# Gates on the exponentials in rows (GpSimd), three attention branches summed feature-major in one PSUM bank

## The diff under test

POOL multiplies each row of exponentials, in place, by the reciprocal of its sum (a power of -1) and its gate, once per group, before PE turns it; "turn" waits for this. DVE scales the compressed weights in rows ("c_scale"), which are then turned and split in two parts. The products of the s group, the w group and the compressed branch of one tile and key/value head add up in bank 7. One "join" per such pair brings the even and odd heads to their partitions (two ACT copies, two DVE additions), and POOL multiplies the result into yT. "back", "out", the copy of the bank per group and the additions on POOL are gone. The queries for the next tile are prepared on POOL in two halves between its groups.

```diff
@@ attention_steps
         steps.append(("values", (j, b)))
-        if b == key_cols(kind, i)[0] // P - 1:
-            steps.append(("copy_o", j))
-            soon.append([1 if i == 0 and g == 0 else 2, ("back", j)])
-            if kind == "w":
-                if g == KVH - 1:
-                    soon.append([4, ("out", i)])
+        if last and kind == "w":
+            steps.append(("join", (i, g)))
@@ POOL
+            def scale_group(n):
+                kind, i, h = units[n]
+                b, h0 = (1 if kind == "s" else 2), h + 1 - HPG
+                pool.wait_ge(probs_ready, n + 1)
+                pool.tensor_tensor(u_coef, sums[:, i % 2, b, h0:h + 1], minus_one[:, :].to_broadcast([P, HPG]),
+                                   ALU.pow).then_inc(pool_chain, 1)
+                rms_chain[0] += 1
+                pool.wait_ge(pool_chain, rms_chain[0])
+                for c in range(HPG):
+                    buf = probs[kind][:, c, 0:key_cols(kind, i)[0]]
+                    at = b * HEADS + h0 + c
+                    e = pool.tensor_scalar(buf, buf, u_coef[:, c:c + 1], gates[:, i, at:at + 1], ALU.mult, ALU.mult)
+                e.then_inc(p_scaled, 1)
+            def gate_y(i, g):
...
+                pool.wait_ge(o_added, jj + 1)
+                y = yT[:, 2 * g:2 * g + 2, tok(i)]
+                pool.tensor_tensor(y, y, o_sum[jj % 2], ALU.mult).then_inc(y_gated, 1)
@@ ACT
-                elif what == "copy_o":
...
-                    nc.scalar.copy(o_T[n % 2][:, :], ps[:, 7, :]).then_inc(o_copied, 1)
+                elif what == "join":
...
+                    nc.scalar.copy(o_half[0:HD], even_odd(ps[HD:P, 7, :])[:, 0])
+                    nc.scalar.copy(o_half[HD:P], even_odd(ps[0:HD, 7, :])[:, 1]).then_inc(o_copied, 1)
@@ PE
                 elif what == "c_values":
-                    pe.wait_ge(bank_empty, bank_use["c_turn", n] + 1)
-                    mm(ps[:, 4 + k % 3, :], probT_c, vc_bd[:, :, :, :].rearrange("p g h d -> p (g h d)"),
-                       True, True).then_inc(turned, 1)
+                    i, g = n
+                    pe.wait_ge(bank_empty, bank_use["c_turn", i] + 1)
+                    for c in range(HPG):
+                        for part in range(2):
+                            m = mm(ps[:, 7, c * P:(c + 1) * P], vc_hl[:, g, c, :], pc_hl[:, part, :], False, False)
+                    m.then_inc(c_done, 1)
                 elif what == "turn":
...
-                    pe.wait_ge(probs_ready, last_unit(j) + 1)
+                    pe.wait_ge(p_scaled, j + 1)
@@ PE values
-                    if b == 0 and j >= 1:
-                        pe.wait_ge(o_copied, j)
+                    if b == 0 and kind == "s":
+                        pe.wait_ge(o_added, 2 * i + g)
...
-                elif what == "back":
...
-                elif what == "out":
@@ DVE
-                elif what == "back":
...
-                    v.tensor_tensor(gated[b].rearrange("p c a d -> p c (a d)"),
-                                    bank.rearrange("p (c x) -> p c x", c=HPG),
-                                    spread(coef[:, 1 + b, hs], 2 * HD), ALU.mult).then_inc(bank_empty, 1)
-                elif what == "out":
...
+                elif what == "join":
...
+                    v.tensor_tensor(o_sum[jj % 2][0:HD], even_odd(ps[0:HD, 7, :])[:, 0], o_half[0:HD], ALU.add)
+                    v.tensor_tensor(o_sum[jj % 2][HD:P], even_odd(ps[HD:P, 7, :])[:, 1], o_half[HD:P], ALU.add
+                                    ).then_inc(o_added, 1)
```

More of the change, by code:

```diff
@@ L139, in attention_steps @@
     steps = [("split_q", 0)] + [("scores", n) for n in range(1 + HPG)]
-    soon = [[2, ("c_turn", 0)], [3, ("c_values", 0)]]
+    soon = [[1, ("c_scale", 0)], [2, ("c_turn", 0)]]
     unit = 1 + HPG
@@ L153, in values @@
         kind, i, g = GROUPS[j]
+        last = b == key_cols(kind, i)[0] // P - 1
+        if last and kind == "w":
+            steps.append(("c_values", (i, g)))
         steps.append(("values", (j, b)))
-        if b == key_cols(kind, i)[0] // P - 1:
-            steps.append(("copy_o", j))
-            soon.append([1 if i == 0 and g == 0 else 2, ("back", j)])
-            if kind == "w":
-                if g == KVH - 1:
-                    soon.append([4, ("out", i)])
+        if last and kind == "w":
+            steps.append(("join", (i, g)))
     for j, (kind, i, g) in enumerate(GROUPS):
@@ L168, in attention_steps @@
         if j % 4 == 3 and i + 1 < PT:
-            soon += [[nk + 4, ("c_turn", i + 1)], [nk + 6, ("c_values", i + 1)]]
+            soon += [[nk + 2, ("c_scale", i + 1)], [nk + 4, ("c_turn", i + 1)]]
         if j % 4 == 1 and i + 1 < PT:
@@ L220, in with_first_tile @@
         out += [x, *after.get(x, [])]
[L221 to L226, removed]
+    at = out.index(("join", (PT - 1, KVH - 1)))
+    out[at + 1:at + 1] = [("out_first", k) for k in range(2 * KC)] + [("woa_lo", k) for k in range(2, KC)]
     return out
@@ L256, in bank_uses @@
     return {x: k for k, x in enumerate(x for x in steps
-                                       if x[0] in ("c_turn", "c_values", "turn", "back", "out"))}
+                                       if x[0] in ("c_turn", "turn"))}
 FM_A = ([("q", j, "dve") for j in range(4)]
@@ L359, in build @@
         ident_r = placed("ident_r", AT_Q + 6 * TOK + P, [P, P], F32R)[:, :]
-        probT_c = view(region_q, 6 * TOK + TILES * P, P)
+        pc_hl = placed("pc_hl", AT_Q + 6 * TOK + 2 * P, [P, 2, P], F32R)
+        o_sum = [view(region_q, 6 * TOK + 4 * P + j * 2 * P, 2, P) for j in range(2)]
         pages = view(region_y, 0, 2 * HALF, 512)
@@ L430, in build @@
         kc_bd = sb("kc_bd", [P, KVH, NB])
-        vc_bd = sb("vc_bd", [P, KVH, HPG, HD])
+        sb("vc_parts", [P, KVH * HPG * 2 * HD])
+        vc_hl = nc.alloc_sbuf_tensor_at("vc_hl", [P, KVH, HPG, 2 * HD], F32R, offset=nc.sbuf_base - 4 * KVH * HPG * 2 * HD)
         gates = sb("gates", [P, TILES, NG])
@@ L448, in build @@
         acc = sb("acc", [P, 512])
-        acc_c = view(region_q, 6 * TOK + TILES * P + P, 512)
         parts = sb("parts", [P, D])
@@ L452, in build @@
         rest_a = parts
-        o_T = [part_sb, part_2]
-        gated_w = sb("gated_w", [P, HPG, 2, HD])
-        gated = [view(region_q, 6 * TOK + 2 * P, HPG, 2, HD), gated_w[:, :, :, :]]
+        o_half = part_sb[:, 0:2 * P].rearrange("p (c q) -> p c q", c=2)
+        u_coef = sb("u_coef", [P, HPG])[:, :]
+        minus_one = sb("minus_one", [P, 1])
         k_new = sb("k_new", [P, 2, NS])
@@ L549, in build @@
         q_lo = sem("q_lo")
-        acc_part = sem("acc_part")
-        acc_s = sem("acc_s")
+        c_scaled = sem("c_scaled")
+        pc_hi = sem("pc_hi")
+        c_done = sem("c_done")
+        p_scaled = sem("p_scaled")
         p_hi = sem("p_hi")
@@ L560, in build @@
         o_copied = sem("o_copied")
-        acc_ready = sem("acc_ready")
+        o_added = sem("o_added")
+        y_gated = sem("y_gated")
         pages_in = [sem("pages_in0"), sem("pages_in1")]
@@ L587, in build @@
         x1_sent = [sem(f"x1_sent{j}") for j in range(3)]
-        x1_in = [sem(f"x1_in{j}") for j in range(3)]
         h1_hi = sem("h1_hi")
@@ L630, in build, with even_odd @@
         nth_turn = {x[1]: f for f, x in enumerate(turn_order)}
+        def even_odd(ap):
+            return ap.rearrange("p (c x q) -> p x c q", x=2, q=P)
         def spread(ap, n, axis=2):
@@ L900, in reload_x1 @@
                 rs = LATE_SAMPLES[i]
-                sp.dma_start(x1_again[i % 3][0:rows(rs), :], x1_dram[tok(rs), :]).then_inc(x1_in[i % 3], 16)
+                sp.dma_start(x1_again[i % 3][0:rows(rs), :], x1_dram[tok(rs), :]).then_inc(xa_in[i % 3], 16)
             sp.wait_ge(pc_done, len(order_c))
@@ L940, in _ @@
             pool.memset(lc[:, :, :], 0.0).then_inc(zeroed, 1)
+            pool.memset(minus_one[:, :], -1.0).then_inc(zeroed, 1)
             pool.memset(kc_bd[:, :, :], 0.0).then_inc(zeroed, 1)
@@ L1012, in _ @@
                            ).then_inc(vn_out, 16)
-            pool.wait_ge(zeroed, 10)
+            pool.wait_ge(zeroed, 11)
             for kind, t in ((0, wc_k), (1, wc_v)):
@@ L1044, in _, with repeat_q @@
             pool.wait_ge(q_zero, 2)
-            def repeat_q(n):
-                if n >= 2:
+            def repeat_q(n, g):
+                if n >= 2 and g == 0:
                     pool.wait_ge(scores_done, 17 * (n - 1))
-                if n == 0:
+                if n + g == 0:
                     pool.wait_ge(fm_dve, counts["dve"])
@@ L1052, in repeat_q @@
                     pool.wait_ge(k_lo, 4)
[L1053 to L1063, removed]
+                gp, other = slice(g * HD, (g + 1) * HD), slice((1 - g) * HD, (2 - g) * HD)
+                hs = slice(g * HPG, (g + 1) * HPG)
+                pool.tensor_copy(q_hh[gp, n % 2, hs, :], qT[gp, :, tok(n)]).then_inc(q_dup, 1)
+                pool.wait_ge(q_dup, 4 * n + 2 * g + 1)
```

(119 more changed lines are left out.)

## The computation

```python
# 8 query heads, 2 key/value heads, head_dim 64; three branches per head
oc  = softmax(q kc + bias) @ vc        # compressed blocks of 64 keys (at most 16)
osl = softmax(q ks + bias) @ vs        # selected blocks: here every causal key
ow  = softmax(q kw + bias) @ vw        # window of 512 keys
g = sigmoid(g_logit + b_gate)          # one gate per token, branch and head
o = g[:, :, 0] * oc + g[:, :, 1] * osl + g[:, :, 2] * ow
y_nsa = o * silu(z_nsa)
```

## The kernel as it stood

| | |
|---|---|
| time, median of 3 | 1105.69 us (1104.64 to 1107.15) |
| profiled execution: its time, its span | 1104.79 us, 1103.0 us |
| busy in the span: PE, DVE, ACT, POOL | 93%, 55%, 41%, 19% |
| chain that ended last, share of PE, DVE, ACT, POOL | 74%, 12%, 6%, 1% |
| 600 to 620 us (attention, tile 6 to 7), busy of 20.00 us: PE, DVE, ACT, POOL | 18.72, 16.96, 14.30, 2.91 |
| granted TensorE clock from 440 to 660 us | 1.00 |

### Its profile

The page is one execution under the profiler, slowest core; times in us unless marked ns, Lnnn a source line. Parts: engine busy times, 40 slices in busy tenths (PEclk is TensorE's granted clock), DMA queues, the critical chain, the costliest instruction groups (busy, mean ns, idle before and its releaser), DMA issues.

```text
span 1103.0 us, 15274 instructions
## 1 busy us (share of the span) xinstructions
PE 1030.6 (93%) x5833; PEld 896.1 (81%) x5833; DVE 602.3 (55%) x1164; ACT 451.2 (41%) x762; POOL 213.2 (19%) x297
## 2 busy tenths in 40 slices
PE   6999999979999976899999898999999999999997
PEld 5889879979999965677777776887888999998884
DVE  5544222232235255888888876444778655564213
ACT  5340110120121354777677672323276655563101
POOL 2210569000000313532331113001021001100000
PEclk9999999989999968999999999999999999999998
DMA  8661024105110500000000121322311111031222
GB/s 272 175 215 44 20 83 100 39 20 153 39 39 20 172 0 1 1 1 1 1 1 2 44 110 58 112 81 98 103 39 39 41 44 46 24 153 64 95 81 81
DMA packets 64566, 74.79 MB, mean 68 GB/s; under 512 B 13665, under 2 KB 48529, under 8 KB 64494
## 3 DMA queue, kind: packets, MB, share of 16 engines
q1 hardware_dynamic: 61902, 70.75, 20.5%
q0 software_dynamic: 2496, 3.04, 0.9%
q10 hardware_dynamic: 96, 0.03, 0.0%
HBM read 62.17 MB, written 16.34 MB: 71 GB/s over the span
## 4 chain that ended last, share of the span: by engine, by line
PE 74%; DVE 12%; ACT 6%; issue 5%; DMA 2%; POOL 1%; DVEq 0%; SPq 0%; ACTq 0%; POOLq 0%
PE ps L1459 68%; PE ps L1463 6%; DVE region_w L2381 3%; DMA region_w<-in_w_in_a 2%; ACT p_hl L1301 2%; ACT region_w L1293 2%; DVE p_hl L2406 1%; DVE region_w L2507 1%; DVE region_w L2509 1%; ACT w_fm_hl L1202 0%; ACT parts L1309 0%; DVE w_fm_hl L2123 0%; DVE gated_w L2417 0%; DVE region_w L2526 0%; DMA region_w<-in_x_prompt 0%
## 5 line engine op out<-in xcount | busy, mean ns | idle before, releaser
L1459 PE MATMUL ps<-hT_hi,w_fm_hl 128*128 128x352 f32 x768 | 155.2, 331 | 1.5 <-DVE region_w L2131 1.5
L1459 PE MATMUL ps<-h1T_hi,w_c_hl 128*128 128x352 f32 x768 | 149.9, 328 | 2.6 <-DVE h1T_lo L2437 1.5
L1459 PEld LDWEIGHTS ps<-h1T_hi,w_c_hl 128*128 128x128 f32 x768 | 129.0, 190 | 4.8 <-ACT region_w L1419 1.7
L1459 PEld LDWEIGHTS ps<-hT_hi,w_fm_hl 128*128 128x128 f32 x768 | 128.8, 192 | 3.4 <-issue 3.2
L1463 PE MATMUL ps<-ident,region_w 128*128 128x128 f32 (+1 forms) x696 | 108.1, 281 | 12.5 <-ACT region_w L1293 6.9
L1463 PEld LDWEIGHTS ps<-ident,region_w 128*128 128x128 f32 (+1 forms) x696 | 87.0, 145 | 37.7 <-DVE p_hl L2406 6.8
L2406 DVE TENSOR_TENSOR p_hl<-ps,p_hl 128x512 fp32r<-128x512 f32 x132 | 90.9, 689 | 46.3 <-ACT p_hl L1301 45.2
L1459 PE MATMUL ps<-p_hl,v_hl 128*128 128x512 f32 x264 | 95.7, 444 | 12.2 <-DVE p_hl L2406 8.7
L1301 ACT CAST p_hl<-ps 128x512 fp32r<-128x512 f32 x132 | 77.5, 587 | 70.8 <-PE ps L1463 69.7
L1293 ACT ACTIVATE region_w<-region_w,negm 128x640 f32<-128x640 f32 (+7 forms) x128 | 94.1, 737 | 5.3 <-DVE negm L2381 4.2
L2381 DVE CUSTOM_DVE_ANT_0 region_w<-ps,region_w 128x640 f32<-128x640 f32 (+7 forms) x128 | 88.5, 700 | 5.3 <-PE ps L1459 4.8
(11 more groups left out here) (341 smaller groups left out, 1804.1 us busy)
## 6 DMA issues: line engine op xcount, KB each, us to landing
region_w<-in_x_prompt SPq DMA_DIRECT2D x16, 512.0 KB, 4.0
region_w<-in_w_in_c SPq DMA_DIRECT2D x16, 512.0 KB, 3.9
region_w<-in_w_in_a SPq DMA_DIRECT2D x12, 512.0 KB, 3.9
rel_rows_dram<-rel_line_dram SPq DMA_DIRECT2D x8, 576.0 KB, 13.3
region_y<-in_w_in_a SPq DMA_DIRECT2D x8, 512.0 KB, 5.7
region_y<-in_cache_nsa SPq DMA_DIRECT2D x16, 256.0 KB, 2.9
region_w<-rel_rows_dram SPq DMA_DIRECT2D x16, 256.0 KB, 5.3
region_w<-in_w_out_a SPq DMA_DIRECT2D x2, 2048.0 KB, 7.5
```

Of the source, the lines that this page charges most:

```text
L1459: return nc.tensor.matmul(out, l, r, start=start, stop=stop, skip_group_check=True)
```

## On the chip

The kernel now needs 11.8% more time.

The changed kernel takes 1235.76 us (median of 5 runs, 1233.25 to 1236.47) against 1105.69 us: a ratio of 1.1179, 95% interval 1.1164 to 1.1193. The profiled execution has a span of 1231.5 us against 1103.0 us.

A forecast was written before the change was run, and what follows sets the result against it. PE, nearly always busy, was taken to be stopped by late exponentials, with GpSimd now added to that path. Added wait 57 us, less 6 of PE work, less 17 of other waits: 34 us slower, 1140 us; range 1112 to 1165 us.

The forecast's parts named there:

- 57 us of added wait: Attention stage: PE's transposes wait for GpSimd's power and scalings; selected groups 55 us less 8 us lead, window groups 10 us.
- 6 us of PE work: PE: transposes (22 us) and eight compressed products (some 8 us) removed, 128 compressed products (24 us) added; net 6 us less.
- 17 us of other waits: Gated evictions leave DVE, with the 7 us transposes waited for; counting other waits around turning back, perhaps 17 us go.
- The selected groups: 16 groups with no slack from last score to first transpose; GpSimd power and scaling cost 55 us, less 8 us lead.
- The power of four sums: GpSimd raises a group's four sums to -1 before scaling; put at 0.55 us by the existing power.
- The scaling: GpSimd scales four rows of up to 1024 elements per group, at the rate of a 1.29 us cast of that size.
- The window groups: Attention stage: these have more lead than the selected groups; those of tiles 2 to 4 add 10 us of wait together.
- the new compressed products: PE gains 128 compressed products at about 188 ns each, 24 us.
- the join: After each pair, it replaces two copies of the sum; forecast as about neutral.
- GpSimd disturbs its neighbours: Rival in the follow-up with scalings off the path: GpSimd's work takes from other engines; over 1200 us; no chance given.
- GpSimd has too much to do: Rival in the head-by-head follow-up: the amount of GpSimd's work costs the time; 1236 us or more; no chance given.

## Review

### Why the prediction was right about the direction and wrong about the size

The forecast was 1140 us, from 57 us of added wait less 6 us of PE work less 17 us of other waits; 1235.76 us was measured, against 1105.69 us before. The main cause was named rightly: GpSimd's power and four scalings stand between a group's last exponential and its first transpose, and PE waits for them, 105.7 us in all. With the same scalings done on a spare buffer, off that path, the kernel took 1096.5 us, less than the 1105.15 us of before in the same comparison. Three steps failed: the size of the added wait, the clock, which stood at nothing in the sum, and the 17 us of other waits that were to go.

**The added wait was put at 57 us and is 106 us.** The selected groups were priced at 55 us, less 8 us for the lead that their scores have. For tiles 2 to 7 that price is 49 us before the lead is taken off, and their waits, 4.08 to 6.86 us each, add up to 64 us. The power of four sums was priced at 0.55 us by a power of one column and takes 1.02 us. The scaling was priced in proportion to the row by a cast of 1291 ns for 1024 elements; that fits the long rows (1202 ns), but 128 elements take 451 ns where the proportion gives 161. With the measured means the power and scalings of these groups come to 57 us, so no lead showed at all; the waits are longer still, as PE already stands idle when the last exponential is not done yet, which it did before the change too (6.9 us in the stage). The window groups were given 10 us, in tiles 2 to 4, because their scores lead by some blocks; their waits in tiles 2 to 6 add up to 32 us, and even tile 5, not counted at all, waits 2.42 and 2.25 us. Tiles 0 and 1 make up the last 9 us.

**The clock was left out of the sum, and cost 49 us, as much as the whole error in the wait.** The forecast took each stop of PE as its own length. But behind a stop of 6.86 us PE worked for 6.3 us at a granted clock of 0.50, and over the stage the clock fell from 0.95 to 0.79. The same matmuls are busy 310.1 us in the changed kernel and 260.9 us with the scalings off the path: 49 us. With 534 transposes of the identity put into the waits, which kept their length, the kernel took 1201.16 us, 34.6 us less, at a clock of 0.90.

**What the change takes away was put at 23 us and is worth about 9 us.** With the waits gone, PE's work in the stage is 260.9 us for 267.0, the forecast 6 us, though not term by term: the new compressed products were put at 24 us and keep PE busy 17.5 us there. The 17 us of other waits did not go: PE's idle time in the stage is 43.3 us there, and 43.0 us before. Before, PE's waits around turning back came to 10 us, and the first values of each pair of groups now wait 9.1 us for the join, which the forecast called neutral. PE's waits before (ACT's copy, GpSimd's addition, DVE's eviction), and with the scalings off the path:

```profile
PE ps L1459 <- ACT parts L1309: 3.0, 2, 2.0
PE ps L1463 <- POOL acc L1094: 4.3, 5, 1.1
PE ps L1463 <- DVE gated_w L2417: 2.2, 4, 0.5
...
PE ps L1485 <- DVE region_q L2433: 9.1, 12, 1.0
```

**The rest of the account.** The changed kernel's stage is 135 us longer than with the scalings off the path: 49 us of clock and 86 us of idling. Against before it is 129 us longer: 106 us of waits for GpSimd and 49 us of clock, less 6 us of PE work and less 20 us, as the other idle times of PE fell from 43 to 23 us. Of these 20 us, 6.9 are the waits for the last exponential, which now lie inside those for GpSimd; the others were not followed up.

**The rivals.** That GpSimd disturbs its neighbours is not what costs the time: with as much of its work in the stage (188.8 us for 187.3), off the path, the kernel was faster than before. The Trainium skill warns of contention between GpSimd and VectorE for certain kinds of DVE instruction, among them those with two inputs in SBUF ("GPSIMD Engine Reference", section "8. Key points"); the trace of the changed kernel agrees:

```profile
429.35 1.27 POOL L1061 TENSOR_TENSOR q_l<-region_q,q_hh 64x512 fp32r<-64x512 f32 x1
429.51 1.16 DVE L2403 TENSOR_TENSOR lc<-lc,coef 128x32 f32<-128x32 f32 x1
```

DVE's product of two SBUF operands ends with GpSimd's subtraction and takes 1.16 us; with the scaling done head by head, where it started just before that subtraction, it took 0.20 us. That is 1 us in one tile. DVE's 1024-wide scores read one operand from PSUM, and they took 1214 or 1215 ns in every trace. That GpSimd has too much to do is not so either: scaled head by head it is busy 224.0 us in the stage, and the kernel took 1156.59 us, with 52.0 us of waits.

### What to carry to other kernels

A step put between two engines that hand over once per group can cost its whole duration, however idle the engine that does it, unless the order of the work gives that group a lead; read the lead of each group from the timeline, and cut the step so that only its last piece stands behind the last input. Where PE is stopped again and again for several microseconds, add what it then loses at the lower clock: here 49 us on 106 us of waits. Work removed from an engine beside the path need not shorten the path: with the evictions gone and the join in their place, and the scalings off the path, PE's idle time in the stage was 43.3 us for 43.0.

### What the runs showed of the hardware

- A power on GpSimd takes 0.55 us for 128x1 and 1.02 us for 128x4: three more elements a row cost 0.47 us.
- A scaling of rows by two column scalars on GpSimd took 451 ns for 128 elements and 1202 ns for 1024, that is about 0.84 ns for each element and some 0.34 us ahead of that. At 1024 elements that is as long as DVE's 1024-wide scores take (1214 ns), another operation.
- With transposes whose result is thrown away in the first 3.77 us of a 5.95 us wait, the granted clock was 1.00 through the wait, where it was 0.71 with PE idle: the four real transposes behind it took 0.66 us, not 1.09. In the next 6.85 us it was 0.75, so the transposes did not hold it for good.
- A DVE product of two SBUF operands that met a GpSimd subtraction took 1.16 us instead of 0.20 us and ended with it.
